# Pitch of the x1, y and h tiles: 320 bytes in place of 296, and a gates' buffer at a multiple of 64 bytes

**Trace summary.** One profiled execution on the slowest core, in us unless ns is written; L12 is line 12 of the kernel. 1 busy time (PEld: TensorE's weight loads), 2 busy tenths in 40 slices (PEclk: granted clock), 3 DMA queues, 4 the chain that ended last, 5 costly groups with the idle time before them and its releaser, 6 DMA issues.

```text
span 785.5 us, 10180 instructions; the slowest of 8 cores (780.6 to 785.5 us)
## 1 busy us (share of the span) xinstructions
PE 774.1 (99%) x3594; PEld 544.6 (69%) x3594; DVE 572.5 (73%) x498; ACT 491.0 (63%) x449; POOL 60.5 (8%) x73
## 2 busy tenths in 40 slices
PE   7999999999999999999999999999999999999997
PEld 5777777787777887887666666666666666666555
DVE  4789998874744555225879888888887888887777
ACT  5678867854343443224777777777777666666564
POOL 1100101031011322000040000000000000000000
PEclk9999999999999999999999999999999999999999
DMA  8995455577854552599999999999999999999981
GB/s 247 326 323 186 131 166 168 170 195 227 229 158 137 172 159 84 152 269 321 336 344 339 326 332 344 337 343 341 332 338 340 344 338 341 327 346 339 345 270 36
DMA packets 33409, 207.32 MB, mean 264 GB/s; under 512 B 4472, under 2 KB 5452, under 8 KB 10192
## 3 DMA queue, kind: packets, MB, share of 16 engines
q1 hardware_dynamic: 30672, 198.76, 77.8%
q0 software_dynamic: 2544, 7.84, 3.8%
q10 hardware_dynamic: 144, 0.08, 0.0%
HBM read 205.39 MB, written 1.26 MB: 263 GB/s over the span
## 4 chain that ended last, share of the span: by engine, by line
PE 85%; SPq 6%; DMA 5%; DVE 1%; ACT 1%; issue 1%; DVEq 0%; ACTq 0%
PE psum L1529 23%; PE psum L1263 22%; PE psum L1471 16%; SPq L523 6%; PE psum L1288 6%; DMA raw<-in_w_down 4%; PE psum L1317 4%; PE psum L1318 4%; PE psum L1319 4%; PE psum L1300 1%; PE psum L1465 1%; DMA raw_context<-in_x_ctx 1%; PE psum L1370 1%; PE psum L1382 1%; PE psum L1441 1%
## 5 line engine op out<-in xcount | busy, mean ns | idle before, releaser
L838 DVE TENSOR_TENSOR lo<-raw,w_hi 128x2048 fp32r<-128x2048 f32 (+3 forms) x121 | 266.6, 2209 | 78.6 <-ACT w_hi L551 78.1
L551 ACT ACTIVATE w_hi<-raw 128x2048 fp32r<-128x2048 f32 (+3 forms) x122 | 219.3, 1802 | 94.9 <-PE psum L1441 28.3
L1471 PE MATMUL psum<-w_hi,h_parts 128*74 128x512 f32 x488 | 124.2, 393 | 2.8 <-DVE lo L838 1.1
L1263 PE MATMUL psum<-x_hi,w_hi 128*128 128x512 f32 x256 | 102.2, 399 | 0.8 <-DVE x_lo L838 0.8
L1471 PEld LDWEIGHTS psum<-w_hi,h_parts 128*74 128x74 f32 x488 | 68.8, 143 | 47.5 <-issue 6.7
L1263 PE MATMUL psum<-x_lo,w_hi 128*128 128x512 f32 x256 | 99.9, 390 | 0.0
L1263 PE MATMUL psum<-x_hi,lo 128*128 128x512 f32 x240 | 93.7, 390 | 0.0
L838 DVE TENSOR_TENSOR lo_r<-raw_r,w_hi 128x2048 fp32r<-128x2048 f32 (+1 forms) x32 | 71.0, 2225 | 14.7 <-ACT w_hi L551 14.6
L1529 PE MATMUL psum<-w_hi,x_hi 128*74 128x512 f32 x256 | 80.2, 394 | 0.0
L1529 PE MATMUL psum<-w_hi,x_lo 128*74 128x512 f32 x256 | 79.9, 393 | 0.0
L551 ACT ACTIVATE w_hi<-raw_r 128x2048 fp32r<-128x2048 f32 (+1 forms) x32 | 59.6, 1864 | 22.0 <-PE psum L1471 10.2
(11 more groups left out here) (288 smaller groups left out, 1071.2 us busy)
## 6 DMA issues: line engine op xcount, KB each, us to landing
raw<-in_w_in SPq DMA_DIRECT2D x36, 1024.0 KB, 8.1
raw<-in_w_down SPq DMA_DIRECT2D x35, 1024.0 KB, 30.1
raw<-in_w_up SPq DMA_DIRECT2D x32, 1024.0 KB, 19.5
raw_r<-in_w_down SPq DMA_DIRECT2D x15, 1024.0 KB, 30.1
raw_r<-in_w_up SPq DMA_DIRECT2D x13, 1024.0 KB, 20.0
raw_x<-in_w_up SPq DMA_DIRECT2D x12, 1024.0 KB, 18.2
raw<-in_w_out SPq DMA_DIRECT2D x8, 1024.0 KB, 7.0
raw_y<-in_w_up SPq DMA_DIRECT2D x4, 1024.0 KB, 22.0
```

Of the source, the lines that this page charges most:

```text
L551: act.activation(WH[i % NW][:, a:b], raw, ACT.Copy).then_inc(hi_done, 1)
L838: dve.tensor_tensor(low, raw, high.bitcast(F32), ALU.subtract).then_inc(lo_done, 1)
L1263: mm = pe.matmul(PS[:, bank, :], w, x[:, k, :], start=(k + p == 0), stop=(k == KT - 1 and p == 2))
L1471: mm = pe.matmul(PS[0:T, 4 + c, :], x, w[:, 512 * c:512 * c + 512], start=False, stop=False)
```

**Old kernel.**

| what | us |
|---|---|
| median of 3 runs | 785.93 (785.14 to 787.38) |
| the profiled execution | 787.09 |
| its span on the slowest core (core 2) | 785.5 |
| spans of all cores | 780.6 to 785.5 |
| PE busy | 774.1 (99%) |
| PEld busy | 544.6 (69%) |
| DVE busy | 572.5 (73%) |
| ACT busy | 491.0 (63%) |
| DMA traffic | 207.32 MB, mean 264 GB/s |

**Task.**

```python
h   = x @ w_in            # RG-LRU branch | gate | band q,k,v | FoX q,k,v | forget logits
y_A = rg_lru(conv4(x branch)) * gelu(gate)      # 8 blocks of 128 channels
y_B = chunk_band_attention(...)                 # 4 heads
y_C = forgetting_attention(...)                 # 4 heads
x   = LN1(alpha * x + concat(rms(y_A), rms(y_B), rms(y_C)) @ w_out)
x   = LN2(alpha * x + relu(x @ w_up)**2 @ w_down)
```

**Change tried.** Tiles of x1, y (hi and lo) and of the split h get a pitch of P = 80 elements; only the first 74 of each are written and read. The final result, which was written over `X1F`, gets a buffer of its own name, `OUT`, with the dense layout, at the same place. `GATES_AT` is rounded up to a multiple of 16 elements (7192 becomes 7200). `H_AT` and the group size in `_slots()` follow: `H_AT` goes from 3824 to 3920, and slot `raw_x2` is given up after 40 up units in place of 48, slot `raw_x3` after 56 in place of 64. `HF`, the h before its split, keeps its pitch of 74.

```diff
+P = 80
@@
-H_AT = X1_AT + KT * T + HT * T
+H_AT = X1_AT + KT * P + HT * T
@@ def _slots():
-        group = (XS_AT + CW * e - H_AT) // (2 * HT * T)
+        group = (XS_AT + CW * e - H_AT) // (2 * HT * P)
@@
-        X1F = r.sb("x1_t", [128, KT, T])
+        X1F = r.sb("x1_t", [128, KT, P])[:, :, 0:T]
-        X1L = r.sb("x1_lo", [128, KT, T], F32R)
+        X1L = r.sb("x1_lo", [128, KT, P], F32R)[:, :, 0:T]
-        YL = r.sb("y_lo", [128, KT, T], F32R)
+        YL = r.sb("y_lo", [128, KT, P], F32R)[:, :, 0:T]
+        OUT = r.sb("y_out", [128, KT, T])
-        r.sb("before_logf_rows", [128, NA * T])
+        r.sb("before_logf_rows", [128, NA * P])
-        YF = sb("y", [128, KT, T])
+        YF = sb("y", [128, KT, P])[:, :, 0:T]
@@
-        X1H = r.sb("x1_hi", [128, KT, T], F32R)
+        X1H = r.sb("x1_hi", [128, KT, P], F32R)[:, :, 0:T]
         HF = r.sb("h_t", [128, HT, T])
-        HHL = r.sb("h_parts", [128, NG, 2, HT, T], F32R)
+        HHL = r.sb("h_parts", [128, NG, 2, HT, P], F32R)[:, :, :, :, 0:T]
@@
-        GATES_AT = PROBS_AT + 5 * NH * T
+        GATES_AT = -(-(PROBS_AT + 5 * NH * T) // 16) * 16
@@
-        YH = r.sb("y_hi", [128, KT, T], F32R)
+        YH = r.sb("y_hi", [128, KT, P], F32R)[:, :, 0:T]
@@ the four writers and two stores of the result
-  X1F[:, k, :]  /  flat(X1F)[:, T * k0:T * k1]
+  OUT[:, k, :]  /  flat(OUT)[:, T * k0:T * k1]
```

More of the change, by code:

```diff
@@ L235, in encoder_step @@
         r = Region()
-        X1F = r.sb("x1_t", [128, KT, T])
+        X1F = r.sb("x1_t", [128, KT, P])[:, :, 0:T]
         r.close()
         r = Region()
-        X1L = r.sb("x1_lo", [128, KT, T], F32R)
+        X1L = r.sb("x1_lo", [128, KT, P], F32R)[:, :, 0:T]
         r.close()
         r = Region()
-        YL = r.sb("y_lo", [128, KT, T], F32R)
+        YL = r.sb("y_lo", [128, KT, P], F32R)[:, :, 0:T]
         r.close()
         r = Region()
-        r.sb("before_logf_rows", [128, NA * T])
+        OUT = r.sb("y_out", [128, KT, T])
+        r.close()
+        r = Region()
+        r.sb("before_logf_rows", [128, NA * P])
         LFC = r.sb("logf_rows", [NH, NK])
         r.close()
-        YF = sb("y", [128, KT, T])
+        YF = sb("y", [128, KT, P])[:, :, 0:T]
         r = Region()
@@ L527, in _ @@
                     sp.wait_ge(*((y_odd, 1) if b in Y_ON_ACT else (y_even, {0: 1, 2: 2, 3: 3}[b])))
-                    sp.dma_start(io["o_y"][:, T * k0:T * k1], flat(X1F)[:, T * k0:T * k1]).then_inc(y_out, 16)
+                    sp.dma_start(io["o_y"][:, T * k0:T * k1], flat(OUT)[:, T * k0:T * k1]).then_inc(y_out, 16)
                 sp.wait_ge(y_out, 16 * 5)
@@ L817, in _ @@
                     for k in range(k0, k1):
-                        t = act.activation(X1F[:, k, :], PS[:, b, T * (k - k0):T * (k - k0) + T], ACT.Identity, bias=scalar(V_B2 + k), scale=scalar(V_G2 + k))
+                        t = act.activation(OUT[:, k, :], PS[:, b, T * (k - k0):T * (k - k0) + T], ACT.Identity, bias=scalar(V_B2 + k), scale=scalar(V_G2 + k))
                     t.then_inc(y_odd, 1)
                 act.wait_ge(y_odd, 2)
-                act.dma_start(io["o_y"][:, T * k0:T * k1], flat(X1F)[:, T * k0:T * k1]).then_inc(y_out, 16)
+                act.dma_start(io["o_y"][:, T * k0:T * k1], flat(OUT)[:, T * k0:T * k1]).then_inc(y_out, 16)
             @block.vector
@@ L1135, in _ @@
                     dve.wait_ge(ty, b + 1)
-                    chain(dve.tensor_tensor(X1F[:, k0:k1, :], PS[:, b, 0:T * (k1 - k0)].rearrange("p (k c) -> p k c", c=T), g, ALU.mult))
-                    dve.tensor_tensor(X1F[:, k0:k1, :], X1F[:, k0:k1, :], shift, ALU.add).then_inc(y_even, 1)
+                    chain(dve.tensor_tensor(OUT[:, k0:k1, :], PS[:, b, 0:T * (k1 - k0)].rearrange("p (k c) -> p k c", c=T), g, ALU.mult))
+                    dve.tensor_tensor(OUT[:, k0:k1, :], OUT[:, k0:k1, :], shift, ALU.add).then_inc(y_even, 1)
             @block.gpsimd
```

**Effect.** Change in run time: +0.63%.

| | before | after |
|---|---|---|
| median, us | 785.74 (6 runs) | 790.84 (6 runs, 789.05 to 791.94) |
| ratio, 95% interval | | 1.0063 (1.0048 to 1.0079) |
| spans of the cores, us | 780.6 to 785.5 | 785.0 to 789.0 |
| PE busy, slowest core, us | 774.1 | 778.8 |

The account below looks back on a forecast made before the run. The prediction took DMA bytes to set the end, with TensorE following by a few us. A slightly better DMA rate counted 0.9 us and the ring slots 0: 785.9 - 0.9 = 785.0 us, range 779.5 to 788.0.

Parts of the forecast that it names:

- no change as the likeliest case: Whole kernel: a time within 0.3% of the kernel before, chance 0.51, against 0.32 for faster and 0.17 for slower.
- Where the padding acts: From the output projection to the end, about 1,700 matmuls: padded operands held as weights can change TensorE's pace.
- the fast step of 226.8 ns: Input projection, weights at a pitch of 2,048 bytes: 226.8 ns against 230.5 in the down stage, a 3.7 ns gap.
- strongest way to the other side: Shorter slot loans and re-planned slot order let queues run dry for about one megabyte, 3.1 us, giving 789 us; slower 0.17.
- The size of the gain: Output projection to end: at most 3.7 ns a matmul, 6.3 us of TensorE; at most 4 us through, 0.9 counted.
- That DMA sets the end: Up stage to end: DMA share 1.00 and a last 34.18 us w_down transfer set the end; TensorE follows closely.
- The ring: Up stage: two ring slots retire eight units earlier; with the DMA share at 1.00, counted as 0 us.
- The gates' buffer: The gates' buffer is used too rarely for its changed place to count; no time was put on it.

**Why the prediction was wrong.**

It said 785.0 us (779.5 to 788.0) and no change as the likeliest case; the kernel took 790.84 us.

**The main cause.** The change lengthened a buffer by 384 bytes, and all tiles behind it moved, among them the input `x_hi` and `x_lo`, from 128 to 0 modulo 256 bytes, while the weights that they meet in the input projection stayed at 128. The input projection has 768 transposed matmuls (weights stationary, x moving) and 384 row-wise ones (x stationary, for v), all with a 128-column stationary operand and 512 columns moved. One follows the other after 227 to 228 ns with both operands at equal places modulo 256, and after 232.5 to 233 ns at a distance (stationary minus moving address, modulo 256) of 128. Over 1152 matmuls that is 5.5 us of TensorE, which is busy for 99% of the span. Shown by three runs: the kernel before with 128 unused bytes ahead of x, so that x and what lies behind it moved and the weights' tiles did not, took 790.37 us beside 784.63; with all tiles moved by the same 128 bytes it took 784.73; and the changed kernel with x moved back onto the weights' place took 782.89.

**Where the padding acts.** The prediction let it act from the output projection on, on the operands whose pitch the diff changes. This step failed first. The output projection already started 5.6 us late on core 2 (362.4 us, before 356.8), and 4.9 us late in the mean of the cores; what followed it cost nothing more (steps of 230.5, 230.8 and 230.0 ns in output, up and down, before 230.9, 230.3 and 230.4). The diff changes lengths, and in a memory that is laid out one buffer behind the other a length moves every tile that follows; the addresses of both programs should have been set beside each other before a stage was called untouched.

**What the fast step of 226.8 ns meant.** The prediction saw this step in the input projection of the kernel before and laid the gap to the down projection's 230.5 ns at the pitch of the stationary tiles, 2,048 bytes against 296. The 2,048 bytes are the pitch of x, which is the moving operand there; the stationary weights' tiles lie 512 bytes apart, and have 128 columns where h has 74. Neither pitch explains the fast step: with both kept, the same matmuls ran at 232.5 ns as soon as x was shifted by 128 bytes. That number was the clue in hand. If TensorE's pace depends on the layout, moving x can cost as much as padding h can save; only the saving was priced, and the loss was on no list, the "strongest way to the other side" included, which named a ring running dry.

**The size of the gain.** The pitch was given at most 3.7 ns a matmul. In the changed kernel it gave nothing in the mean (the steps above). With x moved back 128 bytes the padded kernel gained 1.6 ns in the output projection, 0.6 in up and 1.3 in down, 1.8 us in all; but there the starts of `x1_lo`, `y_lo` and `h_parts` had moved too. Where only the pitch differs from the kernel before, it gained 1.3 ns (`y_hi`) and 0.3 (`x1_hi`). Why not 3.7: a pitch of 296 bytes visits 32 places modulo 256 and one of 320 bytes four, but both hold fast and slow pairs side by side. In the padded kernel with x moved back, matmuls of these three stages take 228.0 ns at a distance of 0, 226.8 at 192, but 232.3 at 64 and 230.4 at 128. Padding to a multiple of 64 keeps both kinds.

**That DMA sets the end.** The prediction took a DMA share of 1.00 and a chain that ended in a 34.18 us transfer as grounds that time of TensorE would hardly come through. It did come through, both ways: about 5.5 us of steps lost gave 5.1 us, and in the changed kernel with x back, about 2 us saved gave 1.7. The chain was that of core 2, the slowest: on 6 of the 8 cores before, and on 5 of the 8 after, no w_down transfer is in the chain. The two cores that have one before are the two longest (783.1 and 785.5 us), the three after likewise (788.2 to 789.0). So a late transfer can add to the longest cores, but the median of a die's cores, 782.2 us on both before, went to 787.6 and 787.1 all the same. A share of 1.00, with transfers of up weights some 20 us in flight, says that there is always something queued, not that its start waits for nothing; in the kernel before the sync queue of core 2 waited 161 us in all for TensorE's up stage to free slots.

**What held.** The ring: the plan of slots came out the same, so the earlier end of two loans cost nothing, as forecast. The gates' buffer: its 16 transposed matmuls went from a median duration of 394 to 395 ns on core 2, nothing to count.

The page "TensorE: Matmul & The Clock Gate" of the Trainium skill says under "Step-by-step: what each phase is for" that TensorE reads the streaming operand and the next weights through two independent ports, and that loading the next weights does not take SBUF read bandwidth from the running matmul. The runs here limit that: where the two lie relative to each other changed the step by 5 ns in 227, so for float32r the two reads are not wholly independent, or something else that depends on both addresses stands behind the step. By that sentence alone the shift of x would have cost nothing; it cost 5.7 us.

**What stays open.** That the load of the next weights collides with the stream of the running matmul is an inference: in the input projection the stationary tiles lie at one place modulo 256 from matmul to matmul, so the runs don't tell the running tile from the next. That 256 bytes is the period rests on one comparison: x shifted by 384 bytes in the changed kernel and by 128 in the kernel before gave the same transposed step, 232.6 and 232.5 ns; a shift of 256 bytes was not run. Why the order by distance is 0 (227 to 228 ns), 192 (229.9), 128 (232.5 to 233), 64 (233.2) was not tried further. The distance is also not the whole rule: the 192 matmuls of the input projection with a 74-column stationary piece of x kept 230.4 and 230.3 ns when their distance went from 216 to 88, while in the other stages 74-column matmuls at 64 to 127 are slower than at 192 to 223. Of the 1.7 us by which the padded kernel with x back is faster, no run parts the pitch from the new starts of `x1_lo`, `y_lo` and `h_parts`.

**What to carry to other kernels.**

When a tile's length changes, print the addresses of all tiles before and after and look at what TensorE reads, not only at what the diff names; a shift of 128 bytes ahead of the input cost 0.8% here. In a kernel that TensorE fills, try stationary and moving operand at the same place modulo 256 bytes where the layout allows it (it was the fastest of four distances for 128-column stationary tiles here), and measure the step of equal matmuls in every stage: the 1.6% between 226.8 and 230.5 ns was a question to ask before padding anything. When the end is read from a chain of waits, read the chain of several cores.

**What the runs showed of the hardware that had not been expected.**

The step of back-to-back 512-column float32r matmuls with a 128-column stationary operand, at a granted clock of 1.00, went by the distance (stationary minus moving address) modulo 256 bytes: 227.2 to 228.2 ns at 0, 229.9 at 192, 232.5 to 233.0 at 128, 233.2 at 64. With 74 columns it varied too, but not by the distance alone: 226.8 ns at 192 and 232.3 at 64 in the output, up and down stages of the padded kernel with x moved back, and 230.4 and 230.3 at 216 and 88 in the input projection. Moving all tiles together by 128 bytes left every stage's mean within 0.1 ns. The weight load itself kept its 188 ns for 128 columns and 143 ns for 74 in both traces.
